# Moving gates, head norms and operand splits in a two-block transformer kernel: small reorderings in six stages

### Which function is being tuned?

```python
def hybrid_mixer(...):                       # first block
    o_a = from_heads(fox_attention(fq, fk, fv, log_f))
    ob = diff_attention(q1, q2, k1, k2, vh, lam, slopes)
    ob = rms_norm(ob, g_subln) * (1.0 - lam_init)
    gate_a = jax.nn.sigmoid(ga + b_gate[:D_MODEL])
    y = gate_a * (o_a @ w_pa) + gate_b * (o_b @ w_pb)

def hybrid_mixer_2(...):                     # second block
    hm = mlstm_chunkwise(mq, mk, mv, i_gate, log_sigmoid(f_gate))
    hm = hm * lax.rsqrt(jnp.mean(hm * hm, axis=-1, keepdims=True) + NORM_EPS)
    hm = hm.reshape(B, S, MLSTM_WIDTH) * mlstm_norm
    y_ml = jax.nn.sigmoid(mo) * hm
    return jnp.concatenate([y_nsa, y_ml], axis=-1) @ w_out

def second_block(...):
    x = x + rms_norm_2(y, mix_norm_post);  h = rms_norm_2(x, xattn_norm_pre)
    y = memory_cross_attention(h, rms_norm_2(mem, mem_norm), w_xq, w_xkv, w_xo)
    x = x + rms_norm_2(y, xattn_norm_post);  h = rms_norm_2(x, ffn_norm_pre)
    y = swiglu_ffn(h, w_gate_up, w_down)
    x = x + rms_norm_2(y, ffn_norm_post)
```

### What does the change do?

Several edits, each local to a stage. In the forget attention the differential heads' root reads its means from PSUM, without VectorE's copy to SBUF in between; TensorE also waits for the ends of the differential attention's stage; VectorE does the dense product's share ahead of the head's part in a beat; and the copies of the finished heads alternate between VectorE and ScalarE. In the mLSTM the sigmoid over the output gates follows the gates' last copy at once, the exponentials of steps 14 and 15 go to their own steps, the products with gates 0 and 1 move to beats 18 and 19, the rest of the last head's norm is dealt out anew over the four token tiles, VectorE splits the projection's second weight piece ahead of that rest instead of behind its first part, and the rotation of the banks is no longer set to 7. In the later stages a copy of keys and values moves behind a split, the first split of the cross attention's output weights moves to step 9, one gain moves ahead of the feed-forward entry's tiles, and in the last norm a tile's finish moves behind the next tile's second half.

```diff
@@ -1400,22 +1400,16 @@
                 if what == "mean" and h == 3:
-                    for w in se_at(("head means", "d")):
+                    for w in se_at(("headmean", "d", 3)):
                         se.wait_ge(*w)
-                    se.activation(heads_rs, heads_rs, ACT.Sqrt, bias=eps_t, scale=1.0 / 128.0).then_inc(
-                        *se_done("roots", ("headroot", "d")))
+                    se.activation(heads_rs, bank("head", "d")[:, 0:16], ACT.Sqrt, bias=eps_t, scale=1.0 / 128.0).then_inc(
+                        *se_done("roots", ("headroot", "d"), ("free", "head", "d")))
...
                     ve_head(h, "d", what, sub_gain)
-                elif what == "mean":
-                    if h == 3:
-                        for w in ve_at(("headmean", "d", 3)):
-                            ve.wait_ge(*w)
-                        ve.tensor_copy(heads_rs, bank("head", "d")[:, 0:16]).then_inc(
-                            *ve_done("head means kept", ("head means", "d"), ("free", "head", "d")))
                 elif what == "table":
@@ -1465,7 +1459,7 @@
                 tick = ticker(HEADS, pe_diff_head)
-                for w in pe_at(("frow",), *kept("fq"), *kept("fk")):
+                for w in pe_at(*S.ends("diff"), ("frow",), *kept("fq"), *kept("fk")):
                     te.wait_ge(*w)
@@ -1512,8 +1506,8 @@
                     if part == "beat":
+                        go(beats, fox_beats(u))
                         tick()
-                        go(beats, fox_beats(u))
                         continue
@@ -1536,7 +1530,7 @@
                                 *ve_done("normalized", ("norm", "ft", u, m)))
-                    elif part == "E" and i == 3 and p == 0:
+                    elif part == "E" and i == 3 and p % 2 == 0:
                         for w in ve_at(("mixed", "ft", u)):
@@ -1569,7 +1563,7 @@
                             se_turn(("ft", u, m), PTF[u % 2][m], kchunks(n), [("mixed", "ft", u - 2)] if u > 1 else [])
-                    elif part == "E" and i == 3 and p:
+                    elif part == "E" and i == 3 and p % 2:
                         for w in se_at(("mixed", "ft", u)):
@@ -3182,7 +3176,7 @@
                        16: [("times", 1), ("square", 2), ("split", 2)], 17: [("mean", 2), ("split", 3)],
-                       18: [("table", 2)], 19: [("spread", 2)]}
+                       18: [("table", 2), ("gate", 0)], 19: [("spread", 2), ("gate", 1)]}
             def ml_beats(s):
@@ -3222,7 +3216,6 @@
                 pool[0] = RING
-                turn[RING] = 7
@@ -3236,11 +3229,11 @@
                     se.wait_ge(*w)
-                se.copy(ogT[:, c, :], bank("og", c)[:, :]).then_inc(*se_done("scalar copies", ("free", "og", c)))
-
-            def se_ogates():
-                for w in se_at(*[("free", "og", c) for c in range(4)]):
-                    se.wait_ge(*w)
+                it = se.copy(ogT[:, c, :], bank("og", c)[:, :])
+                if c < 3:
+                    it.then_inc(*se_done("scalar copies", ("free", "og", c)))
+                    return
+                sstep(it, ("free", "og", c))
                 se.activation(ogT, ogT, ACT.Sigmoid).then_inc(
@@ -3248,27 +3241,11 @@
                     se.wait_ge(*w)
-
-                def powers(u):
-                    h, i = ML[u]
-                    n = 128 * (i + 1)
-                    tab, sc = NB3[h % 2], SR2[u % 5]
-                    for w in se_at(("masked", "m", h), *([("turned", "mt", u - 5)] if u > 4 else [])):
-                        se.wait_ge(*w)
-                    if i:
-                        se.activation(sc[:, 0:128 * i], tab[0][:, 0:128 * i], ACT.Exp, bias=mcol[:, 0, i, h:h + 1])
-                    se.activation(sc[:, 128 * i:n], tab[1][:, 128 * i:n], ACT.Exp,
-                                  bias=mcol[:, 0, i, h:h + 1]).then_inc(*se_done("powers", ("mw", u)))
                 for part, u in steps(16, 3, 4):
                     if part == "beat":
-                        if u == 13:
-                            powers(14)
-                            powers(15)
                         go(beats, ml_beats(u) + (u == 13))
...
                             se_ml_side(what, k)
-                        if u == 18:
-                            se_ogates()
                         continue
@@ -3276,8 +3253,12 @@
                     elif part == "B":
-                        if u < 14:
-                            powers(u)
+                        for w in se_at(("masked", "m", h), *([("turned", "mt", u - 5)] if u > 4 else [])):
+                            se.wait_ge(*w)
+                        if i:
+                            se.activation(sc[:, 0:128 * i], tab[0][:, 0:128 * i], ACT.Exp, bias=mcol[:, 0, i, h:h + 1])
+                        se.activation(sc[:, 128 * i:n], tab[1][:, 128 * i:n], ACT.Exp,
+                                      bias=mcol[:, 0, i, h:h + 1]).then_inc(*se_done("powers", ("mw", u)))
                     elif part == "C":
@@ -3442,9 +3423,9 @@
-            LAST = [("times", 2), ("square", 3), ("gate", 0), ("mean", 3), ("gate", 1), ("table", 3), ("spread", 3),
-                    ("gate", 2), ("times", 3), ("gate", 3)]
-            LAST_TURNS = (slice(0, 4), slice(4, 7), slice(7, 8), slice(8, 10))
+            LAST = [("times", 2), ("square", 3), ("gate", 2), ("mean", 3), ("table", 3), ("spread", 3), ("times", 3),
+                    ("gate", 3)]
+            LAST_TURNS = (slice(0, 3), slice(3, 4), slice(4, 6), slice(6, 8))
@@ -3462,9 +3443,8 @@
             def ve_wout():
-                last_heads(0, ve_ml_side)
                 ve_lead(jobs["wout0"][0])
-                for t in range(1, 4):
+                for t in range(4):
                     last_heads(t, ve_ml_side)
@@ -3482,12 +3462,13 @@
             def se_wout():
+                se_lead(jobs["wout0"][0])
+
                 def high(c):
...
                     se_high(src, hi, "mix", c)
-                se_lead(jobs["wout0"][0])
                 for t in range(4):
@@ -3550,9 +3531,9 @@
                 ve_lead_to(jobs["xkv3"][1])
-                ve_keep("xkv2", value_part(0))(0)
                 ve_norm_low("x_pre", H2, 0)
                 ve_norm_low("x_pre", H2, 1)
+                ve_keep("xkv2", value_part(0))(0)
                 ve_tile_gains("x_pre", 2)
@@ -3584,9 +3565,9 @@
                     se_tile_scale("x_pre", X3[:, t, :], t)
-                se_keep("xkv2", value_part(0))(1)
                 for t in range(2):
                     se_tile_high("x_pre", H2, t)
+                se_keep("xkv2", value_part(0))(1)
                 se_lead_to(jobs["xq0"][0])
@@ -3651,7 +3632,7 @@
                         go(beats, xa_beats(u) + (u == 7))
-                        if u == 6:
+                        if u == 9:
                             ve_lead_to(jobs["xo0"][0])
@@ -3685,7 +3666,7 @@
                         go(beats, xa_beats(u) + (u == 7))
-                        if u == 5:
+                        if u == 9:
                             se_lead_to(jobs["xo0"][0])
@@ -3749,11 +3730,11 @@
                     ve_norm("ffn_pre", X3, 4, H2, "norm", t)
+                gain(2)
                 ve_tile_gains("ffn_pre", 0)
...
                 ve_norm_low("ffn_pre", H2, 1)
-                gain(2)
                 gain(3)
@@ -3893,8 +3874,8 @@
                             ve_tile_bias("ffn_post", t, t + 1)
-                            if t:
-                                ve_tile_finish("ffn_post", yffn, t - 1)
+                    if t:
+                        ve_tile_finish("ffn_post", yffn, t - 1)
                 ve_tile_finish("ffn_post", yffn, 3)
...
             def se_ffn():

```

### What did one profiled run look like?

One profiled execution on the slowest core, in us unless ns is written; L12 is line 12 of the kernel. 1 busy time (PEld: TensorE's weight loads), 2 busy tenths in 40 slices (PEclk: granted clock), 3 DMA queues, 4 the chain that ended last, 5 costly groups with the idle time before them and its releaser, 6 DMA issues.

```text
span 1810.9 us, 25668 instructions
## 1 busy us (share of the span) xinstructions
PE 1756.3 (97%) x10733; PEld 1323.9 (73%) x10733; DVE 892.5 (49%) x1843; ACT 618.5 (34%) x1080; POOL 126.6 (7%) x82
## 2 busy tenths in 40 slices
PE   6999999997999999999999999999999999999998
PEld 5877867886655555555578967667888788888786
DVE  4355554453365555655563577655725532222323
ACT  3334465432111111111252456654624422222222
POOL 1000110221000000000000000011101000000121
PEclk9999999998999999999999999999999999999999
DMA  6511200458999999999926312013421133313201
GB/s 248 203 47 49 92 24 24 140 201 352 409 410 426 426 426 427 426 425 425 398 102 227 113 51 68 1 47 128 163 94 58 48 117 109 109 50 140 93 24 47
DMA packets 76225, 333.55 MB, mean 184 GB/s; under 512 B 6184, under 2 KB 13992, under 8 KB 63177
## 3 DMA queue, kind: packets, MB, share of 16 engines
q1 hardware_dynamic: 72472, 325.04, 45.8%
q0 software_dynamic: 2336, 4.20, 0.6%
q10 hardware_dynamic: 1296, 2.62, 0.4%
HBM read 325.55 MB, written 10.49 MB: 186 GB/s over the span
## 4 chain that ended last, share of the span: by engine, by line
PE 89%; DVE 5%; ACT 3%; issue 1%; DMA 1%; POOL 0%; SPq 0%; DVEq 0%; POOLq 0%; ACTq 0%
PE ps L561 86%; PE ps L980 1%; PE ps L3014 1%; DVE splitr L626 1%; PE ps L2131 1%; DVE arenaf L3096 1%; ACT arenaf L969 0%; DVE arenaf L3114 0%; DMA arenaf<-in_w_out 0%; ACT splitr L637 0%; DVE xf L3405 0%; PE ps L815 0%; DMA xf<-in_x 0%; POOL hr L912 0%; DVE hr L869 0%
## 5 line engine op out<-in xcount | busy, mean ns | idle before, releaser
L561 PE MATMUL ps<-hr,splitr 128*128 128x512 f32 (+1 forms) x2784 | 572.8, 365 | 7.0 <-POOL hr L912 3.8
L561 PEld LDWEIGHTS ps<-hr,splitr 128*128 128x128 f32 x2784 | 471.8, 191 | 87.9 <-issue 6.0
L561 PE MATMUL ps<-splitr,hr 128*128 128x512 f32 (+1 forms) x1488 | 273.9, 343 | 1.0 <-DVE hr L1077 0.8
L561 PEld LDWEIGHTS ps<-splitr,hr 128*128 128x128 f32 x1488 | 234.2, 190 | 34.5 <-DVE hr L1077 1.2
L626 DVE TENSOR_TENSOR splitr<-ring,splitr 128x2048 fp32r<-128x2048 f32 x61 | 142.8, 2342 | 213.0 <-ACT splitr L637 212.9
L2251 DVE TENSOR_TENSOR xf<-xf,ps 128x512 f32<-128x512 f32 x248 | 153.5, 681 | 67.3 <-PE ps L561 67.2
L561 PE MATMUL ps<-arenaf 128*64 128x256 f32 (+7 forms) x1424 | 176.4, 360 | 2.6 <-ACT arenaf L790 1.7
L637 ACT CAST splitr<-ring 128x2048 fp32r<-128x2048 f32 x61 | 116.1, 1906 | 144.4 <-PE ps L561 143.1
L2205 ACT ACTIVATE junkr<-ps,arenaf 64x512 fp32r<-64x512 f32 x62 | 42.3, 682 | 287.8 <-PE ps L561 287.0
L561 PEld LDWEIGHTS ps<-arenaf 128*64 128x64 f32 (+2 forms) x1424 | 107.6, 150 | 43.9 <-issue 12.5
L626 DVE TENSOR_TENSOR splitr<-arenaf,splitr 128x2048 fp32r<-128x2048 f32 x27 | 62.4, 2310 | 101.8 <-ACT splitr L637 101.8
(11 more groups left out here) (421 smaller groups left out, 1960.3 us busy)
## 6 DMA issues: line engine op xcount, KB each, us to landing
arenaf<-in_w SPq DMA_DIRECT2D x23, 2048.0 KB, 15.9
ring<-in_w SPq DMA_DIRECT2D x22, 2048.0 KB, 15.3
splitf<-in_w SPq DMA_DIRECT2D x20, 2048.0 KB, 15.4
hf<-in_w SPq DMA_DIRECT2D x20, 2048.0 KB, 16.4
ring<-in_w_in SPq DMA_DIRECT2D x11, 2048.0 KB, 12.0
otf<-in_w SPq DMA_DIRECT2D x11, 2048.0 KB, 15.4
ring<-in_w_gate_up SPq DMA_DIRECT2D x7, 2048.0 KB, 7.9
arenaf<-in_w_in SPq DMA_DIRECT2D x4, 2048.0 KB, 9.1
```

Of the source, the lines that this page charges most:

```text
L561: return te.matmul(out, lhsT, rhs, start=start, stop=stop)
```

### What were the times without the change?

| | before |
|---|---|
| median of 3 runs, us | 1813.56 (1812.71 to 1816.59) |
| profiled execution, us | 1812.71 |
| its span, us | 1810.9 |
| TensorE busy (PE), us | 1756.3 (97%) |
| VectorE busy (DVE), us | 892.5 (49%) |
| ScalarE busy (ACT), us | 618.5 (34%) |
| GpSimd busy (POOL), us | 126.6 (7%) |
| mean granted TensorE clock | 0.989 |

### Faster or slower?

The kernel now needs 1.3% more time.

The changed kernel takes 1837.84 us (median of 4 runs, 1834.46 to 1838.77) against 1813.16 us: a ratio of 1.0134, 95% interval 1.0120 to 1.0146, so about 24 us slower. The span of its profiled execution (the time from its first to its last instruction) is 1834.4 us, against 1810.9. TensorE's work is the same (10,733 matmuls in both, their order changed only for the last head's norm between the tiles of the output projection). It is busy for 1760.8 us in place of 1756.3, so 4.5 us of the 23.5 are busy time, and the other 19 us are time in which it stands still.

The account below looks back on a forecast made before the run. The prediction took TensorE, busy for 97% of the span, to bound the kernel. It summed 3 (head 1's table) + 1 (late low parts) + 1 (new wait) = 5 us on 1813.6, so 1818.5 us, range 1813 to 1826.

Parts of the forecast that it names:

- TensorE's new wait for the ends of the stage ahead: Start of the forget attention: waiting for the ends of VectorE and ScalarE costs 1 us.
- TensorE had no idle time there: Start of the forget attention, 184 to 230 us: TensorE is busy throughout, and the new wait there is charged 1 us.
- The forecast stall of 3 us: mLSTM: sigmoid and table loads delay head 1's table to about 1225.5 us, so TensorE stalls 3 us.
- The 1 us charged for the late low parts of the last rows: Output projection's first product: low parts come about 2 us late, but the next weights' DMA limits the charge to 1 us.
- the moved splits, copies and gains of these stages at 0 net: Later stages: the moved splits, copies and gains are taken at 0 us net.
- The way that the prediction saw to a faster kernel: mLSTM slack swallows the sigmoid, earlier gates and gains shorten two norm entries: 1809 us; chance of over 0.2% faster 0.10.

Follow-up runs that it names:

- the second block's edits alone: Kernel before plus all edits from the mLSTM to the last norm, none of the forget attention's: 1826.34 us, ratio 1.0064 (1.0048 to 1.0081).

### Why the kernel got slower, and where the prediction went wrong

About 24 us were lost, half of them in the forget attention, where the prediction charged 1 us, and half in the second block, where it charged 4 (with the second block's edits alone the kernel is 11.6 us slower, which leaves some 12.7). In both the main cause is one and the same: a short piece of work that TensorE needs was put behind a long one in the program of VectorE or ScalarE, and the engines run their programs in order.

**The forget attention: charged 1 us, lost 11.7.** The prediction priced only TensorE's new wait for the ends of the stage ahead. That term was right: alone the wait makes the stage 1.17 us longer. The step that failed is leaving out the three other edits of the stage, on the ground that TensorE had no idle time there. No idle time means that the slack of VectorE and ScalarE just sufficed, not how much of it there was; and the row that was read covers 184 to 230 us, while these edits' waits come from 252 to 306 us. In the changed kernel TensorE waits 2.6 us for a transposes' bank, 1.8 us for a head's product and 2.1 us for a finished head's copy. With VectorE's new order and the moved copies alone the kernel is 0.38% slower (interval 0.25 to 0.51), about 6.9 us: the largest single part that was measured. There VectorE waits 3.23 us for ScalarE's half of a weight split, splits for 2.29 us, and then makes a copy of 0.17 us on which a PSUM bank hangs. The root read from PSUM alone costs 0.19% (0.09 to 0.28): the bank then stays taken until ScalarE has split and loaded a table. These don't add up, as both hold the same bank: with VectorE's copy put back into the changed kernel, TensorE waits 3.5 us for the copy in place of 2.6 us for the root. Which part of the 6.9 us is the order's and which the moved copies' wasn't run apart; the wait of 2.1 us for the copy of a finished head stands, by the trace, behind another split on VectorE.

Idle time isn't all of it. Between equal landmarks (the last 113.11 us of the stage before, 124.81 after) the idle time grows from 0.98 to 7.67 us, and the busy time of the same matmuls by 5.0 us:

```profile
191.58:304.69 113.11, 112.13 (x646) 81.35 (x645) 60.60 (x213) 63.91 (x133) 11.06 (x8) 1.00 0.11 38
```

before, and after:

```profile
191.08:315.89 124.81, 117.14 (x645) 85.45 (x645) 60.55 (x212) 63.59 (x132) 11.02 (x8) 0.95 0.10 34
```

The granted clock falls from 1.00 to 0.95: part of the time TensorE runs at 1.2 GHz, not 2.4. Around the wait of 2.6 us that is so in the changed kernel (0.70) and with the root from PSUM alone (0.66), and around the 3.5 us with the order and the copies alone and with VectorE's copy put back (0.66 both); from 250 to 260 us the four profiles with neither wait are at 1.00. The changed kernel also falls to 0.83 from 200 to 220 us, behind TensorE's new wait. With that wait alone the clock stayed at 1.00 there, and with only the mLSTM's gates edited, 1000 us later, it was 0.83 from 210 to 220 us and the forget attention 1.5 us longer. So this part can't be put on an edit; by that run two such stretches of ten us make an estimated 3 of the 11.7 us.

**The mLSTM and the output projection: 3 + 1 us forecast, 4.0 lost.** The mechanism was the one named: the sigmoid and its table loads go ahead of step 14's exponential, VectorE's table of head 1 comes late, and TensorE waits for it. The forecast stall of 3 us is how much later TensorE gets to that table (forecast at about 1225.5 us, where it read it at 1222.87 before): counted from the same matmuls some 20 us ahead, it starts on it 2.85 us later than before (21.65 us behind them in place of 18.80). How long it stands there depends on when it arrives: 5.56 us in the changed kernel, at a granted clock of 0.93 in the second ten us behind those matmuls, but 2.6 us with the second block's edits alone (0.63) and 2.3 us with the sigmoid and the late exponentials alone (0.61); in all three it starts 2.85 us later. So the delay is that of ScalarE's and VectorE's programs, the same at 0.93 and at 0.61, and the length of the wait in the changed kernel overstates it. The 1 us charged for the late low parts of the last rows came out at 1.2 us from there to half the projection, in part by luck: that wait grew by 0.6 us only (0.79 to 1.35), and a wait of 0.9 us for a PSUM bank, which wasn't forecast, came with it. The sigmoid and the late exponentials alone make the stage 3.3 us longer and the kernel 0.15% slower (0.06 to 0.25). A switch of tables costs 1.31 us here: the copy ahead ends at 1226.97, the load starts at 1226.98, and the sigmoid at 1228.28. The Trainium skill (ScalarE: Activation LUTs, What ACT_TABLE_LOAD costs) gives about 1283 ns for the load, which this trace bears out, and 1380 ns more for a drain, of which these rows show nothing.

**The later stages: taken at 0, lost 8.4 us.** This is the second step that failed: the prediction took the moved splits, copies and gains of these stages at 0 net and priced none of them. At the cross attention's entry (4.0 us) the copies of the keys and values went behind the token splits, but the copy also frees the PSUM bank that TensorE's next transposes take; in the changed kernel:

```profile
1316.10 1.75 DVE L869 TENSOR_TENSOR hr<-arenaf,hr 128x512 fp32r<-128x512 f32 x1
...
1317.77 0.68 DVE L778 COPY arenaf<-ps 128x512 f32<-128x512 f32 x1
1318.50 2.86 PEld L815 LDWEIGHTS ps<-con,junkf 128*128 128x128 f32 x16 [3.78 <-DVE arenaf L778]
1318.51 3.26 PE L815 MATMUL ps<-con,junkf 128*128 128x128 f32 x16 [3.36 <-DVE arenaf L778]
```

The transposes follow the copy by 0.06 us, after 3.36 us of waiting; before, they followed it by 0.05 us (the copy started at 1299.25, they at 1299.99) without a wait. In the cross attention (3.2 us) the weight split moved from steps 5 and 6, where TensorE has dense products of 3.01 and 5.73 us beside it, to step 9, where nothing dense is left:

```profile
1389.73 1.91 ACT L637 CAST splitr<-ring 128x2048 fp32r<-128x2048 f32 x1
...
1391.67 2.29 DVE L626 TENSOR_TENSOR splitr<-ring,splitr 128x2048 fp32r<-128x2048 f32 x1 [2.23 <-ACT splitr L637]
...
1393.88 0.42 DVE L3646 TENSOR_REDUCE cells<-ps 128x1 f32<-128x256 f32 x1
...
1395.40 2.02 PE L561 MATMUL ps<-arenaf 128*128 128x128 f32 x12 [2.90 <-ACT arenaf L987]
```

The softmax's maximum waits for VectorE's split, the exponential and the copy behind it, and TensorE for them: 2.90 us. At the feed-forward entry (1.2 us) the wait for GpSimd's split grows from 3.8 to 4.3 us, in the three kernels with these edits and in no other; the 0.7 us of busy time beside it can't be put on the edit, as with only the root read from PSUM the entry is 0.9 us longer too, with that wait at 3.8. The moved finish in the last norm changes nothing (0.1 us). With the second block's edits alone the kernel is 0.64% slower (0.48 to 0.81), 11.6 us, its stages losing close to what they lose in the changed kernel (the cross attention 4.6 us, at a granted clock of 0.97 for 1.00). The edits of these later stages were only run together, so which edit costs what is read from the waits, not shown by undoing one.

**The range** (1813 to 1826) was too narrow because terms that hadn't been priced were entered as 0, not as unknown. The second block's edits alone reach its upper end (1826.3 us). The way that the prediction saw to a faster kernel, that the slack ahead of the table swallows the sigmoid, didn't come about: the start on the table moved by 2.85 us.

### What carries over to other kernels?

When a kernel's matmul engine never waits, a reordering on the other engines has little to win, so price every moved instruction by the longest thing it now stands behind, its cross-engine waits included. Ask of each PSUM bank whose instruction frees it: a copy of 0.17 us that frees a bank belongs ahead of a split of 2.29 us. Put long splits in the steps in which the matmul engine has dense work beside the handoffs, and edits that delay the same event aren't summed.

### What did the runs show of the hardware that wasn't expected?

The granted clock can fall in a stretch that no edit touches and in which TensorE never stands still, and it need not fall behind a wait of 1.15 us. It was 0.83 from 210 to 220 us, with TensorE busy for 10.00 of the 10 us, where the kernel before had only the root read from PSUM, where it had only VectorE's order and the moved copies, and where only the mLSTM's gates were edited, so that the code up to there was that of the kernel before; it was 1.00 there in the kernel before and where it had only TensorE's new wait. In the mLSTM, which has the same code in both, the kernel before was at 0.63 and 0.68 for twenty us, and at 1.00 and 0.83 where only the root is read from PSUM:

```profile
1214.00:1224.00 10.00, 9.37 (x33) 5.71 (x33) 6.51 (x24) 5.87 (x12) 0.03 (x1) 0.63 0.00 0
1224.00:1234.00 10.00, 9.01 (x42) 7.08 (x42) 4.98 (x9) 5.04 (x8) 2.71 (x2) 0.68 0.01 2
```

before, and with the root from PSUM as the only edit:

```profile
1220.90:1230.90 10.00, 7.74 (x44) 5.16 (x44) 8.35 (x26) 6.59 (x14) 1.27 (x1) 1.00 0.00 0
1230.90:1240.90 10.00, 10.00 (x55) 8.91 (x56) 4.08 (x7) 7.65 (x8) 1.48 (x1) 0.83 0.01 2
```

From the sparse attention to half the projection that kernel was 3.8 us shorter, 2.3 of them in the mLSTM and half the projection (81.02 us in place of 83.33); the 3.8 us are more than the whole kernel lost by that edit (3.4 us). What sets it off in such a stretch stays open. A stage's loss in one profile can so be off by some 4 us, and the median of several executions is the better measure of a single edit.
